# One encoder layer with experts on eight cores: expert x rows transposed two blocks ahead, and a first norm stage with more buffers

### What is the reference?

```python
# x (16, 2048, 1024) float32, mem (16, 256, 1024), positions (16, 2048)
h = _rmsnorm(x, g_mix); proj = h @ w_in          # q,k,v | conv x,B,C | mem q | 3 gates
# A: dilated windowed attention, 3 groups of 4 heads, QK-norm, partial rotary (cos, sin)
# B: cb * conv3(cc * cx);  M: cross-attention of 4 heads into rmsnorm(mem)
merged = g0 * (o_attn @ w_pa) + g1 * (z_conv @ w_pc) + g2 * (o_mem @ w_pm)
x = x + merged @ w_out
h2 = _rmsnorm(x, g_ffn)
# top-1 group of 4, top-2 of its 8 experts; 32 experts, FF 512
y = (silu(xb @ w_gate[e]) * (xb @ w_up[e])) @ w_down[e]     # rows grouped by expert
x = x + sum over the two experts of weight * y
```

### What was edited?

In the expert loop the x rows are transposed two blocks ahead, into two PSUM banks in turn (the second was free) and three SBUF buffers; the activation transposes are put between the fourth and fifth gate matmul; ScalarE does the activation copy ahead of the next silu; output rows have 5 buffers in place of 6. In the first norm stage only the first sequence's tables are built (the second's move into the first merge stage), the first row tile is asked for ahead of the barrier, eight row buffers and four normed buffers replace four and two, ScalarE does Square into a buffer of its own and copies every second transposed tile, masks are built in bf16 in place, and the first attention weights are asked for after the third normed row. The last stage has 4 buffers in place of 5.

```diff
-NY = 6
+NY = 5
+NSUM = 4
+    XB = [PB[0][:], PF[4][:].bitcast(BF16).rearrange("p (k q) -> p k q", k=8)]
...
+    xs = xt + [xa.alloc("xs%d" % i, [128, D], F32) for i in range(4)]
+    hs = hb + [xa.alloc("hs%d" % i, [128, D], BF16) for i in range(2)]
+    junk = xa.alloc("junk", [128, D], BF16)
...
-    xgT = [ar.alloc("xgT%d" % i, [128, 8, 128], BF16) for i in range(2)]
+    xgT = [ar.alloc("xgT%d" % i, [128, 8, 128], BF16) for i in range(3)]
...
 # tensor: experts
-                if b >= 1:
-                    e.wait_ge(s_xe, b)
+                if b >= 2:
+                    e.wait_ge(s_xe, b - 1)
...
-                proj(PF[0][:], ... xgT[b % 2] ..., 8).then_inc(s_gmm, 1)
+                for k in range(8):
+                    if k == 4 and b >= 1:
+                        act_transpose(b - 1)
+                    ins = e.matmul(PF[0][:], lhsT=xgT[b % 3][:, k, :], rhs=wall[...], start=k == 0, stop=k == 7)
...
-            x_transpose(0)
+            for b in range(2):
+                x_transpose(b)
             for b in range(NBLK + 1):
                 if b < NBLK:
                     gate(b)
-                if b >= 1:
+                    up(b)
+                else:
                     act_transpose(b - 1)
-                if b < NBLK:
-                    up(b)
-                if b + 1 < NBLK:
-                    x_transpose(b + 1)
+                if b + 2 < NBLK:
+                    x_transpose(b + 2)
                 if b >= 1:
                     down(b - 1)
...
 # scalar: first norm stage
+        def rope_sin(q):
+            e.wait_ge(s_ang, q + 1)
+            dst = (sinT if q % 2 == 0 else cosT)[:, q // 2 * 48:(q // 2 + 1) * 48, :]
+            e.activation(out=dst, in_=dst, func=AF.Sin).then_inc(s_sin, 1)
+        def first_row(t):
+            e.wait_ge(s_xs[t % 8], 16 * (t // 8 + 1))
...
+            e.activation(out=junk[:], in_=xs[t % 8][:], func=AF.Square, accum_out=sq).then_inc(s_nsq, 1)
+            e.wait_ge(s_nsq, t + 1)
+            e.activation(out=sq, in_=sq, func=AF.Sqrt, scale=1.0 / D, bias=eps_c[:, 0:1]).then_inc(s_nrt, 1)
...
-                for q in range(2 * NSEQ):
-                    ... Sin ...
-                for t in range(NT):
-                    norm_row(xt[t % 4], ..., hb[t % 2])
+                for t in range(NT + 2):
+                    if t < NT:
+                        first_row(t)
+                    if t >= 2 and t % 2 == 1:
+                        e.wait_ge(s_ntr, t - 1)
+                        e.activation(out=hT[:, :, (t - 2) * 128:(t - 1) * 128], in_=PB[1][:], func=AF.Copy).then_inc(s_n0[1], 1)
+                for q in range(2):
+                    rope_sin(q)
 # scalar: merge
+                if u in (3, 5):
+                    rope_sin(2 + (u - 3) // 2)
 # scalar: experts
             for b in range(NBLK + 1):
+                if b >= 1:
+                    actT_write(b - 1)
                 if b < NBLK:
                     silu(b)
                 if b >= 1:
-                    actT_write(b - 1)
                     y_copy(b - 1)
 # vector: first norm stage
-                for q in range(NSEQ):
-                    rope_tables(q)
+                rope_angle(0)
+                rope_table(0, sinT, 0.0)
+                rope_table(0, cosT, PI / 2)
...
+                for t in range(NT + 2):
+                    if t < NT:
+                        if t >= 4:
+                            e.wait_ge(s_ntr, t - 3)
+                        norm_row(xs[t % 8], gmixB, t, hs[t % 4])
+                    if t >= 2 and t % 2 == 0:
+                        e.wait_ge(s_ntr, t - 1)
+                        e.tensor_copy(out=hT[:, :, (t - 2) * 128:(t - 1) * 128], in_=PB[0][:]).then_inc(s_n0[0], 1)
 # vector: merge
+                    if u == 1:
+                        rope_angle(1)
+                        rope_table(1, sinT, 0.0)
+                    elif u == 3:
+                        rope_table(1, cosT, PI / 2)
 # vector: experts
-                if b >= 2:
-                    e.wait_ge(s_umm, b - 1)
-                e.tensor_copy(out=xgT[b % 2][:], in_=PB[0][:]).then_inc(s_xe, 1)
+                if b >= 3:
+                    e.wait_ge(s_umm, b - 2)
+                e.tensor_copy(out=xgT[b % 3][:], in_=XB[b % 2]).then_inc(s_xe, 1)
...
 # gpsimd
-        build_mask(0, 256, [(0, -1, 1), (128, 1, -1)])
+        build_mask(maskG, 256, [(0, -1, 1), (128, 1, -1)])    # bf16, in place, no VectorE copy
...
+        e.wait_ge(s_nh, 3)
         load_qkv(0, 0)
 # sync: first x tile before the barrier, eight in flight; sums with NSUM = 4
-            for i in range(NSLOT):
+            for i in range(NSUM):
                 e.wait_ge(s_ymm, 2 * (NBLK - NSLOT + i + 1))
                 load_x1(i)
```

More of the change, by code:

```diff
@@ L166, in build_nc @@
     mT = nc.alloc_sbuf_tensor_at("mT", [128, 8, SEQ], BF16, offset=R_OFF + 32 * KB)
[L169 to L172, removed]
+    ang, angk, angi = [], [], []
+    for b, off in ((0, R_OFF + 64 * KB), (1, XT_OFF)):
+        ar = Arena(nc, off, off + 8 * KB)
+        ang.append(ar.alloc("ang%d" % b, [128, 48, 8], F32))
+        angk.append(ar.alloc("angk%d" % b, [128, 48, 8], F32))
+        angi.append(ar.alloc("angi%d" % b, [128, 48, 8], I32))
     ar = Arena(nc, R_OFF, R_OFF + 106 * KB)
@@ L309, in build_nc @@
     s_gmx, s_cld = sem("gmix_loaded"), sem("const_loaded")
-    s_tmpf, s_tmpc, s_idf = sem("tmpf_built"), sem("tmpf_copied"), sem("identf_built")
+    s_idf = sem("identf_built")
     s_st = sem("experts_staged")
@@ L315, in build_nc @@
     s_xt = [sem("xt_loaded%d" % i) for i in range(4)]
+    s_xs, s_n0 = [sem("xs_loaded%d" % i) for i in range(8)], [sem("first_T_copied%d" % i) for i in range(2)]
     s_nsq, s_nrt, s_nrc = sem("norm_sumsq"), sem("norm_sqrt"), sem("norm_recip")
@@ L355, in build_nc @@
     s_xz, s_hot, s_tab = sem("xg_zeroed"), sem("block_onehots_built"), sem("row_table_step")
-    s_cnt, s_ohl = sem("expert_counts"), sem("row_onehots_built")
-    s_widx, s_rowi = sem("widx_ready"), sem("row_table_ready")
+    s_ohl = sem("row_onehots_built")
+    s_tabs = sem("weight_then_row_table_ready")
     s_w = [sem("w_loaded%d" % q) for q in range(NSLOT)]
@@ L365, in build_nc @@
     s_ysc = [sem("y_scattered%d" % i) for i in range(NY)]
-    s_sx, s_sy = [sem("sum_x1_loaded%d" % i) for i in range(NSLOT)], [sem("sum_y_loaded%d" % i) for i in range(NSLOT)]
-    s_sum, s_out = sem("rows_summed"), [sem("out_stored%d" % i) for i in range(NSLOT)]
+    s_sl = [sem("sum_rows_loaded%d" % i) for i in range(NSUM)]
+    s_sum, s_out = sem("rows_summed"), [sem("out_stored%d" % i) for i in range(NSUM)]
     NSTAGE = 5
@@ L388, in tensor_program, with transpose_row @@
     def tensor_program(e):
-        def transpose_row(src, n):
+        def transpose_row(src, n, first=False):
             e.wait_ge(s_nh, n + 1)
-            if n >= 2:
-                e.wait_ge(s_nT, n - 1)
+            if first:
+                if n >= 2:
+                    e.wait_ge(s_n0[n % 2], n // 2)
+            elif n >= NT + 2:
+                e.wait_ge(s_nT, n - 1 - NT)
             for k in range(8):
@@ L530, in memory_conv @@
                 transpose_row(hb[m % 2], b * 18 + 16 + m)
-            e.wait_ge(s_nT, b * 18 + 18)
+            e.wait_ge(s_nT, b * 18 + 2)
             conv_units(b, 0)
@@ L630, in outproj @@
                     e.wait_ge(s_nh, n + 1)
-                    e.wait_ge(s_nT, n)
+                    e.wait_ge(s_nT, n - NT)
                     for k in range(8):
@@ L639, in routing @@
                 ins = e.matmul(PF[2][:, 0:32], lhsT=ones_b[:], rhs=Ab[:, t, :], start=t == 0, stop=t == 2 * NT - 1)
-            ins.then_inc(s_cnt, 1)
+            ins.then_inc(s_rmm, 1)
             for h in range(2):
@@ L672, in gate @@
                 w0 = (b % NSLOT) * WROW
-                proj(PF[0][:], lambda k: xgT[b % 2][:, k, :], lambda k: wall[:, w0 + k * 512:w0 + (k + 1) * 512], 8).then_inc(s_gmm, 1)
+                for k in range(8):
+                    if k == 4 and b >= 1:
+                        act_transpose(b - 1)
+                    ins = e.matmul(PF[0][:], lhsT=xgT[b % 3][:, k, :], rhs=wall[:, w0 + k * 512:w0 + (k + 1) * 512], start=k == 0, stop=k == 7)
+                ins.then_inc(s_gmm, 1)
             def up(b):
@@ L715, in tensor_program @@
                 for t in range(NT):
-                    transpose_row(hb[t % 2], t)
+                    transpose_row(hs[t % 4], t, first=True)
             barrier(e, k + 1)
@@ L727, in tensor_program @@
         row_table()
-        e.wait_ge(s_rowi, 1)
+        e.wait_ge(s_tabs, 2)
         experts()
     def scalar_program(e):
+        def rope_sin(q):
[4 more added lines that the diff above has]
+            e.wait_ge(s_xs[t % 8], 16 * (t // 8 + 1))
+            if t >= 8:
+                e.wait_ge(s_nh, t - 7)
+            if t >= 1:
+                e.wait_ge(s_nsq, t)
+            sq = stat[:, t % 8:t % 8 + 1]
```

(86 more changed lines are left out.)

23 lines of the change are left out of this document (7 added, 16 removed).

### What did one profiled run look like?

How to read it: one execution, slowest core, us unless ns; L and a number is a source line. 1 busy time by engine, 2 the same in 40 slices (tenths; PEclk the granted TensorE clock), 3 DMA queues, 4 the chain that set the end, 5 groups by cost and what they waited for, 6 DMA issues and landing times.

```text
span 2837.1 us, 39957 instructions; the slowest of 8 cores (2764.7 to 2837.1 us)
## 1 busy us (share of the span) xinstructions
PE 2222.6 (78%) x12564; PEld 1151.9 (41%) x12564; DVE 1363.6 (48%) x2333; ACT 931.0 (33%) x1799; POOL 473.1 (17%) x630
## 2 busy tenths in 40 slices
PE   2587779989998978777998999984888988889100
PEld 1255524434444745552443444564344444444000
DVE  6576745443435856674544344568223332323333
ACT  3355543432223735554343222330222222222000
POOL 0220001011100012000100110000444444444000
PEclk9998889999998979888999999987999999999655
DMA  5899967759956789996654892345665765677998
GB/s 148 105 116 119 112 92 84 90 64 116 127 71 176 251 100 117 118 106 86 95 79 62 114 133 39 127 163 177 243 215 181 283 226 209 256 251 272 294 327 329
DMA packets 106409, 445.12 MB, mean 157 GB/s; under 512 B 26331, under 2 KB 27355, under 8 KB 95328
## 3 DMA queue, kind: packets, MB, share of 16 engines
q0 software_dynamic: 79728, 312.58, 58.9%
q1 hardware_dynamic: 24176, 113.22, 12.4%
q10 hardware_dynamic: 2304, 16.78, 1.4%
HBM read 709.59 MB, written 192.41 MB: 318 GB/s over the span
## 4 chain that ended last, share of the span: by engine, by line
PE 65%; DVE 12%; DMA 8%; issue 8%; ACT 2%; POOLq 2%; DVEq 1%; another core or an unknown queue 0%; POOL 0%; ACTq 0%; SPq 0%
PE pf L399 50%; PE pb L399 8%; DMA sumY<-ys 5%; POOLq L384 2%; DVE xgT L1333 2%; DMA out<-sumX 1%; PE pf L463 1%; PE pf L484 1%; PE pf L619 1%; DVE rp L1060 1%; DVE ycv L1125 1%; DMA wall<-wst,widx 1%; PE pb L686 1%; PE pb L664 1%; DVE sumX L1365 1%
## 5 line engine op out<-in xcount | busy, mean ns | idle before, releaser
L399 PE MATMUL pf<-wall,xgT 128*128 128x512 bf16 x1520 | 363.3, 382 | 68.0 <-DVE xgT L1333 62.0
L399 PE MATMUL pf<-hT,wmg 128*128 128x512 bf16 x1536 | 346.4, 382 | 5.5 <-DVEq L384 5.5
L1340 DVE TENSOR_TENSOR actb<-pf,sa 128x512 bf16<-128x512 f32 x95 | 65.7, 691 | 409.0 <-PE pf L399 395.4
L884 ACT ACTIVATE sg<-pf 128x512 f32<-128x512 f32 x192 | 114.5, 597 | 413.6 <-PE pf L399 413.6
L399 PEld LDWEIGHTS pf<-wall,xgT 128*128 128x128 bf16 x1520 | 139.5, 98 | 247.9 <-issue 114.6
L399 PE MATMUL pf<-hT,wcv 128*128 128x512 bf16 x960 | 229.6, 393 | 3.0 <-DVE memT L990 2.2
L399 PEld LDWEIGHTS pf<-hT,wmg 128*128 128x128 bf16 x1536 | 151.2, 99 | 191.4 <-issue 13.2
L399 PE MATMUL pf<-wqkv,hT 128*128 128x512 bf16 x768 | 188.5, 405 | 27.1 <-POOLq L384 19.6
L399 PE MATMUL pf<-wall,actT 128*128 128x512 bf16 x760 | 179.5, 379 | 1.0 <-ACT actT L935 1.0
L1182 DVE TENSOR_TENSOR mtmp<-pf,sg 128x512 f32<-128x512 f32 x64 | 44.3, 692 | 266.0 <-PE pf L399 262.0
L1484 POOL DMA_INDIRECT wall<-wst,widx x95 | 95.7, 1007 | 325.9 <-PE pf L399 218.8
(11 more groups left out here) (233 smaller groups left out, 3764.8 us busy)
## 6 DMA issues: line engine op xcount, KB each, us to landing
wst<-w_exp POOLq DMA_DIRECT2D x192, 512.0 KB, 32.1
sumY<-ys SPq DMA_DIRECT2D x16, 2048.0 KB, 41.3
xres<-x SPq DMA_DIRECT2D x32, 512.0 KB, 4.2
x1s<-x1t SPq DMA_DIRECT2D x32, 512.0 KB, 3.0
sumX<-x1s SPq DMA_DIRECT2D x16, 1024.0 KB, 32.3
out<-sumX ACTq DMA_DIRECT2D x16, 1024.0 KB, 12.0
wmg<-w_mg POOLq DMA_DIRECT2D x32, 384.0 KB, 7.8
wqkv<-w_qkv POOLq DMA_DIRECT2D x18, 512.0 KB, 11.1
```

The costliest lines, as they stand in the source:

```text
L399: ins = e.matmul(out, lhsT=lhs(k), rhs=rhs(k), start=k == 0, stop=k == nk - 1)
L884: e.activation(out=sg[j][:], in_=PF[j][:], func=AF.Sigmoid).then_inc(s_sg, 1)
L1340: e.tensor_tensor(out=actb[b % 2][:], in0=PF[1][:], in1=sa[b % 2][:], op=ALU.mult).then_inc(s_mul, 1)
```

### What were the times without the change?

| what | value |
|---|---|
| median of 3 runs | 2840.03 us (2828.61 to 3002.2) |
| profiled execution, its own time | 2838.67 us |
| its span, slowest core (core 1) | 2837.1 us |
| spans of the cores | 2764.7 to 2837.1 us |
| granted clock, mean of each core | 0.908 to 0.914 |
| busy: TensorE / VectorE / ScalarE / GpSimd | 2222.6 / 1363.6 / 931.0 / 473.1 us |
| chain that ended last | TensorE 65%, VectorE 12%, DMA 8%, issue 8% |

### Did it help?

The edit saved 2.8% of the run time.

The changed kernel took 2760.69 us (median of 4 runs, 2756.52 to 2764.78) beside 2846.82 us before: ratio 0.9718, 95% interval 0.9662 to 0.9774. Run again on a later occasion the changed kernel took 2772.07 us beside 2809.7 us before, ratio 0.9867, interval 0.9847 to 0.9887. So the change is faster both times, but by 2.8% and by 1.3%: the changed kernel moved by 11 us between the two, the kernel before by some 30 us. Most of this document is about why the kernel before moves so much.

What follows compares the result with a forecast made beforehand. The prediction took TensorE, held by one wait per block, to pace the expert loop, and VectorE's norm to set attention's start. It summed 60 + 29 - 6 = 83 us, giving 2757 us, range 2725 to 2792.

Steps and rivals of the forecast that it cites:

- The first stage: First norm stage: with one sequence's tables VectorE begins near 15 us, attention starts at about 55 us; 29 us saved.
- the 13.25 us wait for the first attention weights: End of the first norm stage: weights asked for earlier land behind the norm; counted within the 29 us saved.
- the step that failed: Expert loop: x copied a block earlier removes the gate's 62.0 us wait for VectorE's copy; about 60 us back.
- The activation transposes have enough to hide behind: Expert loop: half a gate, the x transposes and the down matmuls still hide the multiply; no separate size given.
- The clock: Expert loop: TensorE's granted clock should hold, as it was 1.00 at 100% busy in another stage.
- The rival: Denser expert loop draws the clock to 0.83: loop 705 us for 585, whole about 2877 us; slower had chance 0.02.
- near 99% busy: Expert loop: TensorE's expected busy share once the wait for the x copy is gone, from 88.13 of 100 us.
- The 6 us given back: Merge stage: table work and ScalarE's table switches, some 3 us; last stage: fewer row loads ahead and in flight, some 3 us.

### Why was the prediction right in its time and partly wrong in its reasons?

**The outcome and its cause.** The changed kernel took 2760.69 us against 2846.82 us; 2757 us in a range of 2725 to 2792 us had been forecast. Two things made it faster. The first norm stage ends 25 to 31 us earlier on the eight cores: with the expert loop of before put back and all else of the change kept, every core was still 23 to 42 us faster than before, most by 30 to 34. And the expert loop no longer stops when TensorE's completions reach VectorE late. With two additions that make VectorE's copy of the transposed x 1.7 us late in every block, the old order took 2891.41 us and the new one 2777.75 us. That second share is large only where such delays fall on the slowest core. In the profiled pair they did: the slowest core's loop fell from 641.8 us (core 1) to 597.9 us (core 4, the new slowest).

**The first stage: right in its sum (29 us forecast, 29.3 us measured on core 4), wrong in what paces it.** The forecast had VectorE norming 16 rows at its old pace from about 15 us on, and attention starting at 55 us; it started at 53.5 to 54.9 us. In fact norming began at 13.0 us, caught up with the loads, and then waited for them until 37.0 us, three times for 2.4 to 2.7 us: one row tile's load is 19.52 us of the chain. Loads of eight row tiles, the constants and the first weights are in flight together, the DMA engines are busy for 80% or more of every slice from 3 to 45 us, and a row tile took 12.6 to 15.3 us (medians) from issue to landing. That both limits end near 50 us was luck. That the 13.25 us wait for the first attention weights would vanish behind the norm was right; the loads were issued at 17.9 us.

**The expert loop: the step that failed.** The prediction said that what keeps TensorE from its own pace is one wait per block for VectorE's copy of x, 62.0 of 68.0 us, and that about 60 us would come back. That was read from the slowest core alone, on which the wait stood in 68 of the 95 blocks. Core 1 did lose its 62.0 us of waits (loop 641.8 to 577.6 us). But five of the eight cores had waited only 2.4 to 3.1 us for the copy, and core 4, with 28.3 us of waits for expert weights already, went from 601.3 to 597.9 us and became the slowest. The metric could not gain more in the loop than the distance to the next core, 641.8 - 597.9 = 44 us. On the later occasion, on which the kernel before showed none of its runs near 2835 us, the whole change was worth 38 us, some 30 of them the first stage's: there the loop's order was worth 8 us or so. With a quarter of the expert weights' traffic left all loops took 557 to 559 us, so weights, and not the copy, were what held the new slowest core at 597.9 us. A view of the waits core by core, before the change, would have shown it.

**"The activation transposes have enough to hide behind": right and unimportant.** With them after the gate again the kernel took 2768.38, 2768.67 and 2780.45 us, around the 2772.07 us of the changed kernel's second measurement. The block of lead does the work: in that kernel up to 59 of 91 copies on a core were late, and no gate waited for one. The reverse, the new place without the lead, took 2778.3 us but met at most 4 late copies on a core, so it shows nothing on this.

**The clock: right.** The rival was a fall to 0.83 in the denser loop, and 2877 us. Core 4 of the changed kernel from 2300 to 2400 us (us, busy PE, PEld, DVE, ACT, POOL, clock, DMA share, GB/s):

```profile
2300.00:2400.00 100.00, 99.65 (x617) 51.29 (x615) 34.66 (x51) 31.98 (x51) 51.55 (x52) 1.00 0.67 239
```

TensorE is busy 99.65 us of 100 at a granted clock of 1.00, the 2.4 GHz level. The forecast "near 99% busy" holds in such stretches and not where weights are late: over 1965 to 2542 us core 4 was busy 546.69 of 577 us, at a granted clock of 0.98.

**The 6 us given back: not seen.** The prediction took off two terms of some 3 us, for the table work in the merge stage and for the last stage's fewer buffers, and had no row for either. From the last matmul to the end it was 201.0 us before and 199.9 us after on the slowest cores; that stage moved 333 GB/s before and 324 GB/s after with the DMA engines at a share of 1.00 in a window of 60 us, so no loss from four buffers in place of five is to be seen; no run changed that number alone. From the first attention matmul to the expert loop, table work included, it was 1910.0 us before on core 1 and 1902.4 us after on core 4, while the eight cores scatter over 1901 to 1917 us. The measured terms, from slowest core to slowest core, add up: 29.5 + 7.6 + 43.9 + 1.1 = 82.1 us, as the spans do (2837.1 - 2755.0). The forecast 29 + 60 - 6 = 83 us came out by a loop share too large by 16 us and losses that did not come, which is luck.

On the last stage the Trainium skill ("HBM Reference", Specifications (TRN2)) says that two cores which share a memory domain get about 358 GB/s each when both stream. By that rule the stage would stay near its limit whatever the number of buffers; the 324 to 333 GB/s here agree with it, though no run here had one core of a pair idle.

**What stays open.** Why completions come late on cores 0 to 3 in some executions and not in others. In one late block of core 1 before the change the multiply started at 2302.40 us, and ScalarE's copy, released by the first half of the down matmuls that follow, at 2302.58 us: the late signal arrived about when the next group's did. The lateness goes with another oddity of the traces. Before the change each of the signals that TensorE raises once per block is recorded 94 to 96 times on cores 4 to 7, but some of them only 65 to 92 times on cores 0 to 3. Over all profiled executions the cores with the fewest recorded landings of DMAs are those with over 40 late signals (9966 to 10382 landings, beside 12270 and more on cores 4 to 7). Whether the recording itself holds the signals up, or both have one cause, no run tells. Nor is there a trace of the six runs of the kernel before at 2829 to 2839 us; that late completions made them rests on which cores were the slowest, and in the one at 2839.20 us the clock of one die was also slightly lower (0.899 to 0.906). The Trainium skill ("Perfetto Trace Analysis", Tensor Engine Instruction) says that a matmul's recorded end is an estimate and that the semaphore goes out only after PSUM has acknowledged the write; so the gap behind a recorded end is where such a delay has to show. The trace agrees as far as it goes: from the recorded end of the up matmuls to VectorE's multiply it is 0.24 us as a rule, and 1.10 to 1.73 us in the late blocks of the kernel before. Open too are the 11 us between the two measurements of the changed kernel.

### What carries over to other kernels?

When the metric is the slowest core, list the wait that you mean to remove for every core before you price it: it is worth at most the distance to the next core that does not have it. An order in which a cross-engine round trip fits with 0.3 us to spare is not hidden but lucky; a block of lead costs one more buffer and one more bank, and left at most 0.2 us of waits for the copy on any core here, with signals up to 6.2 us late. And test such a share by making the delay yourself, in both orders, since one that comes and goes cannot be undone on command.

### What did the runs show of the hardware?

- VectorE started its multiply 0.24 us behind the recorded end of TensorE's matmuls as a rule, and 1.20 to 1.73 us behind it in 48 of 95 blocks of one core of the kernel before, since the semaphore was raised that late; with the activation transposes after the gate, signals were up to 6.2 us late on cores 2 and 3. The granted clock was no lower for it (0.912 to 0.914 on cores 0 and 1). But for single blocks only the cores of one die had it, and the number of late blocks changed from one execution to the next: on core 1, 16 late copies in one profile of the changed kernel and 7 in another.
- Two additions of 128x512 float32 on VectorE that did not hold up anything took 1.48 us a block, 95 times, and cost the kernel 6 us of 2772 at most.
- With eight row tiles of 512 KB, the constants and the first weights in flight at once, a row tile took 12.6 to 15.3 us (medians) to land on core 4; in the kernel before, with four row buffers and nothing else in flight, 4.9 us.
- Waits for weights that left TensorE idle for up to 5.2 us at a time also cost it clock: 566.65 us of busy time in the loop at a mean granted clock of 0.98, beside 556.80 us at 1.00 with a quarter of the weight traffic.
